# Lone slabs of modulation weights placed side by side in TensorE's order

**Profile.** One profiled execution on the slowest core, in us unless ns is written; L12 is line 12 of the kernel. 1 busy time (PEld: TensorE's weight loads), 2 busy tenths in 40 slices (PEclk: granted clock), 3 DMA queues, 4 the chain that ended last, 5 costly groups with the idle time before them and its releaser, 6 DMA issues.

```text
span 778.4 us, 10504 instructions
## 1 busy us (share of the span) xinstructions
PE 765.5 (98%) x4081; PEld 620.9 (80%) x4081; DVE 467.9 (60%) x613; ACT 393.0 (50%) x562; POOL 67.5 (9%) x84
## 2 busy tenths in 40 slices
PE   8999999999999999999999999999999999999996
PEld 6668766778888898888788877777898888888885
DVE  3567776587766554636674435447568776545355
ACT  3447877454344343535534456666455545334363
POOL 2106121010000000002440000000010000000001
PEclk9999999999999999999999999999999999999998
DMA  9999478928676467457487535316475655553601
GB/s 290 338 347 347 163 276 323 327 75 301 239 230 202 122 220 257 167 194 251 160 296 249 194 109 192 129 59 187 138 229 165 196 183 181 198 196 128 216 27 55
DMA packets 91024, 158.71 MB, mean 204 GB/s; under 512 B 3319, under 2 KB 34259, under 8 KB 89952
## 3 DMA queue, kind: packets, MB, share of 16 engines
q1 hardware_dynamic: 88336, 151.04, 58.2%
q0 software_dynamic: 2352, 6.91, 2.9%
q10 hardware_dynamic: 288, 0.10, 0.1%
HBM read 156.95 MB, written 1.08 MB: 203 GB/s over the span
## 4 chain that ended last, share of the span: by engine, by line
PE 92%; DVE 2%; issue 1%; ACT 1%; DMA 1%; POOL 1%; POOLq 0%; SPq 0%; DVEq 0%; ACTq 0%
PE PS L1047 24%; PE PS L1049 23%; PE PS L1048 23%; PE PS L1059 6%; PE PS L1060 3%; PE PS L1265 2%; PE PS L1225 2%; PE PS L1294 1%; PE PS L1320 1%; DMA raw<-in_w_ada 1%; PE PS L1171 1%; PE PS L1069 1%; PE PS L1068 1%; PE PS L1070 1%; PE PS L1127 1%
## 5 line engine op out<-in xcount | busy, mean ns | idle before, releaser
L1659 DVE TENSOR_TENSOR wlo<-raw,whi 128x2048 fp32r<-128x2048 f32 (+3 forms) x124 | 278.4, 2249 | 144.3 <-ACT whi L1411 129.2
L1411 ACT ACTIVATE whi<-raw 128x2048 fp32r<-128x2048 f32 (+3 forms) x124 | 226.0, 1823 | 158.6 <-PE PS L1049 156.0
L1047 PE MATMUL PS<-whi,hT 128*128 128x512 f32 (+1 forms) x584 | 230.2, 394 | 2.6 <-DVE hT L1711 1.7
L1049 PE MATMUL PS<-whi,hT 128*128 128x512 f32 (+1 forms) x584 | 223.0, 382 | 0.0
L1048 PE MATMUL PS<-wlo,hT 128*128 128x512 f32 (+1 forms) x584 | 222.8, 381 | 0.0
L1047 PEld LDWEIGHTS PS<-whi,hT 128*128 128x128 f32 x584 | 109.9, 188 | 30.4 <-issue 9.8
L1049 PEld LDWEIGHTS PS<-whi,hT 128*128 128x128 f32 x584 | 109.8, 188 | 21.8
L1048 PEld LDWEIGHTS PS<-wlo,hT 128*128 128x128 f32 x584 | 110.1, 189 | 18.6
L1047 PE MATMUL PS<-whi,hidT 128*128 128x512 f32 x216 | 84.5, 391 | 0.0
L1049 PE MATMUL PS<-whi,hidT 128*128 128x512 f32 x216 | 84.1, 390 | 0.0
L1048 PE MATMUL PS<-wlo,hidT 128*128 128x512 f32 x216 | 84.1, 389 | 0.0
(11 more groups left out here) (268 smaller groups left out, 801.4 us busy)
## 6 DMA issues: line engine op xcount, KB each, us to landing
raw<-in_w_in SPq DMA_DIRECT2D x34, 1024.0 KB, 5.1
raw<-in_w_ff SPq DMA_DIRECT2D x32, 1024.0 KB, 5.4
raw<-in_w_ada SPq DMA_DIRECT2D x16, 1024.0 KB, 6.6
raw<-in_w_gate SPq DMA_DIRECT2D x10, 1024.0 KB, 5.9
raw<-in_w_up SPq DMA_DIRECT2D x10, 1024.0 KB, 5.2
raw<-in_w_down SPq DMA_DIRECT2D x10, 1024.0 KB, 5.0
raw<-in_w_ada SPq DMA_DIRECT2D x16, 512.0 KB, 8.3
raw<-in_w_out SPq DMA_DIRECT2D x8, 1024.0 KB, 5.8
```

The lines of the kernel that those rows point to most:

```text
L1047: pe.matmul(o, ah, wh, start=(k == 0), stop=False)
L1049: return pe.matmul(o, al, wh, start=False, stop=end)
L1411: act.activation(split_view(whi, i)[:, c], slab_view(raw, slot, i)[:, c], ACT.Copy).then_inc(hi_made if i else part_whi, 1)
L1659: dve.tensor_tensor(split_view(wlo, i)[:, c], slab_view(raw, slot, i)[:, c], whole(split_view(whi, i))[:, c], ALU.subtract).then_inc(lo_ma ...
```

**Old kernel.**

| | before |
|---|---|
| time, median of 3 (lowest to highest) | 780.04 us (779.47 to 780.46) |
| span of the profiled execution | 778.4 us |
| TensorE busy | 765.5 us (98%) |
| VectorE busy | 467.9 us (60%) |
| ScalarE busy | 393.0 us (50%) |
| chain that ended last, TensorE's share | 92% |
| TensorE's waits in all, 70 to 150 us | 0.2 us |
| SyncE's queue waiting for `ada` products (L1171), 60 to 140 us | 12.7 us in 5 waits |

**Task.**

```python
cond = jax.nn.silu(c)                           # 1 x 1024
mod = cond @ w_ada[l] + b_ada[l]                # 1024 x 6144 weights
sh1, sc1, g1, sh2, sc2, g2 = jnp.split(mod, 6, axis=-1)
h = _modulate(x, ln1_g[l], sh1, sc1)
u = h @ w_in[l]
...
fox_out = _fox_attention(fq, fk, fv, log_f)     # softmax(q k^T + forget terms), causal, times v
diff_out = _diff_attention(...)                 # difference of two softmaxes, times v
x = x + g1[:, None, :] * (mixed @ w_out[l])
h2 = _modulate(x, ln2_g[l], sh2, sc2)
```

**Patch.** Three slabs move in TensorE's list; `ada:9` goes up to `ada:8`, ahead of `values:0`; `ada:10` goes down to `ada:11`; `ada:12` goes down to `ada:13`, behind `scores:4`. No other engine's list, transfer or wait is edited. What the waits count stays the same.

```diff
 PE_ORDER = written("""
 diff0.6 heads:0 diff0.7 scores:0 heads:1 diff1.0 scores:1 diff1.1 diff1.2 probsT:0.0 diff1.3 heads:2 probsT:0.1
-ada:8 values:0 ada:9 scores:2 diff1.4 diff1.5 probsT:1.0 heads:3 diff1.6 probsT:1.1 diff1.7 diff2.0 values:1
-ada:10 scores:3 diff2.1 diff2.2 probsT:2.0 diff2.3 heads:4 probsT:2.1 ada:11 values:2 ada:12 scores:4 ada:13
+ada:8 ada:9 values:0 scores:2 diff1.4 diff1.5 probsT:1.0 heads:3 diff1.6 probsT:1.1 diff1.7 diff2.0 values:1
+scores:3 diff2.1 diff2.2 probsT:2.0 diff2.3 heads:4 probsT:2.1 ada:10 ada:11 values:2 scores:4 ada:12 ada:13
 diff2.4 probsT:3.0 heads:5 diff2.5 probsT:3.1 diff2.6 values:3 diff2.7 scores:5 ada:14 ada:15 probsT:4.0 heads:6
```

**Predicted.** The prediction took TensorE to bound the stretch from 70 to 150 us. Waits, load and joins, +1.65 + 1.4 - 0.65 = +2.4 us, gave 782.4 us, range 780.8 to 784.2.

**Outcome.** The edit hardly moved the run time (+0.34%).

The changed kernel takes 783.18 us (median, 782.92 to 783.75) against 780.09 us for the kernel before in the same runs: ratio 1.0034, 95% interval 1.0024 to 1.0045, or +3.1 us. The forecast was 782.4 us, in a range of 780.8 to 784.2.

The account below looks back on a forecast made before the run.

Parts of the forecast that it names:

- The uncovered copies: At three `scores` that lose the slab ahead, TensorE waits 0.55 us each for ScalarE's copy from bank 5: +1.65 us.
- The load: Slab 13's load, issued near 109.6 us after slab 10's products, makes TensorE wait 0.9 to 2.9 us; 1.4 us taken.
- The joins: Slabs placed together on TensorE save 0.22 us a pair, at most 0.65 us for three pairs.

**Why the prediction was right, and what it mis-sized.**

**Main cause.** The change adds no work but, in the main, two kinds of waits of TensorE, which had almost none here before (0.2 us): 3 x 0.53 us of idle time for ScalarE's copies out of PSUM bank 5, which the moved slabs had covered, and 0.88 us for the load of slab 13. The move of slab 10 costs most of the three, since it makes one of the first kind and all of the second. Slab 10 of the modulation weights was moved 8 us down TensorE's list. The load of slab 13 reuses its buffer, as the fifth load behind it (a ring of five buffers), and waits until slab 10 is multiplied, so it was issued at 110.03 us instead of 101.81 us and took 4.88 us; slab 13 could start about 6.05 us after slab 10 (108.91 to 114.96 us). Before, 11.43 us lay between the two, and the load was there long before. Moving slab 10 alone cost 2.3 us (+2.20 us on the stretch from slab 8 to the end of the attention), and the change with only slab 10 put back cost 1.0 us instead of 3.1 us. The load is still the smaller cost of the whole change: with the wait for it taken away (slab 13 multiplied two pieces later) +1.96 of the +2.68 us stayed, mostly the copies.

**The uncovered copies: right, slightly too low.** The prediction said that each slab moved away from between `values` and `scores` uncovers ScalarE's copy of PSUM bank 5, at 0.55 us. After the change the `scores` starts 1.40 us behind the `values` (89.63 to 91.03 us), where 0.80 us was enough before (109.45 to 110.25 us): 0.60 us each, at three places, with 0.53 us shown as idle. With slab 10 put back, two such waits were all of TensorE's new waiting.

**The load: right in mechanism, too high in size.** The forecast was a landing at about 114.4 to 116.4 us and a wait of 1.4 us; slab 13 started at 114.96 us, 0.95 us later than directly behind slab 12 (113.02 + 0.99 = 114.01 us), the low end of the 0.9 to 2.9 us that the forecast allowed. The queue was empty (no bytes moved from 105 to 110 us), and the load came near the shortest landing seen before (4.8 us), as the trace before allowed. The Trainium skill, page "DMA: Bandwidth & Descriptors", section "Anatomy of one DMA — SWDGE (gpsimd) path", gives a fit for loads issued from GpSimd of 2.0 us plus the bytes at 436 GB/s, by which 1 MB would be an estimate of 4.4 us; this load was issued from SyncE and the trace has 4.88 us, which decides here. The same section of the Trainium skill says that a DMA's wait for a semaphore is held on the issuing sequencer; the trace agrees, SyncE's queue waiting 24.3 us for these products after against 12.7 us before.

**The joins: overstated.** 0.65 us was put in for three joins, from busy times (2 x 1.07 - 1.92 = 0.22). Starts give less, because neighbouring rows overlap: a pair occupies 1.85 us (87.78 to 89.63 us) against 0.99 us (108.46 to 109.45 us) and 1.00 us (110.25 to 111.25 us) for two lone slabs before, a gain of 0.14 us. And only two pairs joined, as slab 13 waited for its load. The gain was 0.28 us.

**Missed.** With slab 10 gone from ahead of it, TensorE comes to the `heads` step 4 (the first differential head) before VectorE has normalised its input: VectorE's step ended at 107.88 us and the `heads` step started at 108.02 us, 0.19 us late. From the `values` of pair 1 to this step takes 7.51 us; with the slab out (1.00 us less) and the copy uncovered (0.60 us more), the 7.72 us of the kernel before would give 7.32 us. It comes with slab 10's move and not with an earlier copy: with slab 10 alone moved it is 7.51 us too, and with slab 10 alone put back 7.72 us again.

**The sum.** 3 x 0.60 + 0.95 - 0.28 + 0.19 = 2.66 us, against +2.68 us on the stretch; the prediction had 1.65 + 1.4 - 0.65 = 2.4 us. The total held in part by luck: the load, 0.45 us too high, made up for joins put 0.37 us too high; copies put 0.15 us too low and the missed 0.19 us then left the forecast 0.26 us short. The timed difference of 3.1 us has an interval of 1.9 to 3.5 us, which holds both.

**What the sum does not tell.** The terms do not add as causes. From slab 10 on, two routes led to slab 13: TensorE's own work, with the third copy in it, and slab 10's buffer, with the load in it. The second was longer by 0.95 us. The first two copies lie ahead of slab 10 and so on both routes; the third copy's wait lies inside the second: with slab 12 put back that wait vanished, the wait for the load grew from 0.88 to 1.37 us, and the stretch stayed at +2.64 us. With the load's wait taken away instead (slab 13 multiplied two pieces later), +1.96 us was left, mostly the three copies (1.80 us). So slab 10's move alone is worth +2.20 us, the moves of 9 and 12 together +1.00 us, and all three not 3.20 but 2.68 us.

**What to carry to other kernels.**

A step that looks like filler in a tuned list may be the cover of somebody's copy, and the release of a buffer whose next load is needed soon: before it is moved, look at what the next step waits for, and count the ring forward to the load that reuses its buffer. A release moved later needs issue plus landing (here 6 us from the slab's start) before the reuse is needed. Price a join by starts of neighbouring rows, not by busy times, and read the chain of waits before crediting a wait: a row of idle time can lie beside the route that sets the end.

**What was not expected of the hardware.**

Joining two slabs of plain fp32 products saved just 0.14 us, though the rows of the lone slabs last 1.07 us. The load of 1 MB that went out into an idle queue took much the same each time, 4.78 to 4.88 us from issue to release in the three kernels that waited for it, while the loads of this stretch together have a median of 7.0 us.
